# Softmax sums of four heads in one bank, and output tiles one place earlier

### Which function is being tuned?

```python
h = rmsnorm(x, pre_w)
P = h @ w_in                                   # 1024 -> 2816
y_conv = bg * conv3_causal(cg * xc)            # 384 columns
y_pool = pool_linear(trailing_mean(xp) - xp)   # 384 columns, windows 2, 4, 8, 16
y_att  = softmax(q @ k.T / 8) @ v              # 4 heads of 64, k and v from rmsnorm(mem)
y = concat(y_conv * silu(gc), y_pool * silu(gp), y_att * silu(ga)) @ w_out
out = x + rmsnorm(y, post_w)
```

### What was edited?

From the third pass on (c of 2 and more), the sums of all four heads go into one PSUM bank, 32 equal rows for each head, by eight matmuls with 32 columns of ones, issued behind the second pair's value matmuls. One Ln and one Exp on ScalarE then make all reciprocals of the pass. VectorE's product of a pair, once one instruction over 128 partitions, becomes four over 32 partitions each. The result of both pairs goes to R[1]. Also, from the fourth pass on the output tiles of the pass before stand one place earlier: y0 behind the q blocks, y1 behind the gates, y2 ahead of the attention, y3 ahead of the bg blocks (in the last pass y2 and y3 stay behind bg). The orders on ScalarE and VectorE and the loads of the residual follow.

```diff
@@ -48,19 +48,23 @@
     order += [("s", 1, 1, 1), ("in", "cg0", 1), ("y", 0, 0), ("in", "cg1", 1), ("attn", 1, 0), ("in", "cg2", 1)]
     order += [("attn", 1, 1), ("y", 0, 1), ("in", "bg0", 1), ("in", "bg1", 1), ("in", "bg2", 1), ("y", 0, 2)]
     for c in range(2, nch):
-        more = c + 1 < nch
+
+        ys = [("y", c - 1, i) for i in range(4)]
         order += blocks("xp", 3, c)
         if c == 2:
             order += [("y", 0, 3)]
-        order += blocks("q", 2, c) + blocks("gp", 3, c)
-        order += blocks("gc", 3, c) + blocks("ga", 2, c) + [("y", c - 1, 0)]
+        order += blocks("q", 2, c)
+        if c > 2:
+            order.append(ys.pop(0))
+        order += blocks("gp", 3, c) + blocks("gc", 3, c) + blocks("ga", 2, c) + [ys.pop(0)]
         order += [("s", c, 0, 0), ("in", "xc0", c), ("s", c, 0, 1), ("in", "xc1", c)]
-        order += [("s", c, 1, 0), ("in", "xc2", c), ("s", c, 1, 1), ("y", c - 1, 1)]
+        order += [("s", c, 1, 0), ("in", "xc2", c), ("s", c, 1, 1)]
+        if c + 1 < nch:
+            order.append(ys.pop(0))
         order += [("attn", c, 0), ("in", "cg0", c), ("attn", c, 1), ("in", "cg1", c), ("in", "cg2", c)]
-        if more:
-            order += [("y", c - 1, 2)] + blocks("bg", 3, c) + [("y", c - 1, 3)]
-        else:
-            order += blocks("bg", 3, c) + [("y", c - 1, 2), ("y", c - 1, 3)]
+        if c + 1 < nch:
+            order.append(ys.pop(0))
+        order += blocks("bg", 3, c) + ys
     order += [("y", nch - 1, i) for i in range(4)]
     return order
 
@@ -125,8 +129,9 @@
             for i in range(2):
                 take(("s", s[1], (s[2] * 2 + i) * 2 + s[3]))
         elif s[0] == "attn":
-            take(("o", s[1], s[2]))
-            take(("d", s[1], s[2]))
+            take(("o", s[1], s[2]), 1 if s[1] < 2 else 4)
+            if s[1] < 2 or s[2] == 1:
+                take(("d", s[1], s[2]))
         elif s[0] == "y":
             if s in (("y", nch - 2, 3), ("y", nch - 1, 0), ("y", nch - 1, 1), ("y", nch - 1, 3)):
                 ring_pair(s)
@@ -430,12 +435,20 @@
                         ins = e.matmul(ps[i * 64:(i + 1) * 64, bo, :], lhsT=v_sb[:, mb, h * 64:(h + 1) * 64],
                                        rhs=E[:, h * 2 + mb, :], start=(mb == 0), stop=(mb == 1))
                 ins.then_inc(s_fill[bo])
-                bd = take(("d", c, p))
-                for i in range(2):
-                    for mb in range(2):
-                        ins = e.matmul(ps[i * 64:(i + 1) * 64, bd, :], lhsT=ones_b[:, 0:64],
-                                       rhs=E[:, (p * 2 + i) * 2 + mb, :], start=(mb == 0), stop=(mb == 1))
-                ins.then_inc(s_fill[bd])
+                if c < 2:
+                    bd = take(("d", c, p))
+                    for i in range(2):
+                        for mb in range(2):
+                            ins = e.matmul(ps[i * 64:(i + 1) * 64, bd, :], lhsT=ones_b[:, 0:64],
+                                           rhs=E[:, (p * 2 + i) * 2 + mb, :], start=(mb == 0), stop=(mb == 1))
+                    ins.then_inc(s_fill[bd])
+                elif p == 1:
+                    bd = take(("d", c, 1))
+                    for h in range(4):
+                        for mb in range(2):
+                            ins = e.matmul(ps[h * 32:(h + 1) * 32, bd, :], lhsT=ones_b[:, 0:32], rhs=E[:, h * 2 + mb, :],
+                                           start=(mb == 0), stop=(mb == 1))
+                    ins.then_inc(s_fill[bd])
 
             def out_proj(c, i):
                 b = take(("y", c, i))
@@ -613,6 +626,13 @@
                 evacuate(("d", c, p), R[p][:], AF.Ln)
                 read_out(("d", c, p))
                 e.activation(out=R[p][:], in_=R[p][:], func=AF.Exp, scale=-1.0).then_inc(s_rec)
+
+            def recip_all(c):
+
+                e.wait_ge(s_yta, 2 * c)
+                evacuate(("d", c, 1), R[0][:], AF.Ln)
+                read_out(("d", c, 1))
+                e.activation(out=R[0][:], in_=R[0][:], func=AF.Exp, scale=-1.0).then_inc(s_rec)
 
             def exp_table():
                 e.activation(out=dummy[:, 0:1], in_=eps_col[:], func=AF.Exp)
@@ -721,11 +741,15 @@
                     post_norm(0, 3)
                 for p in range(2):
                     query(c, p)
+                y = 0
+                if c > 2:
+                    post_norm(c - 1, 0)
+                    y = 1
                 silu_table()
                 for name in ["gp0", "gp1", "gp2", "gc0", "gc1", "gc2", "ga0", "ga1"]:
                     gate(name, c)
                 exp_table()
-                post_norm(c - 1, 0)
+                post_norm(c - 1, y)
                 exps(c, 0, 0)
                 conv_in(c, 0)
                 exps(c, 0, 1)
@@ -733,19 +757,24 @@
                 exps(c, 1, 0)
                 conv_in(c, 2)
                 exps(c, 1, 1)
-                post_norm(c - 1, 1)
-                recip(c, 0)
-                recip(c, 1)
+                if c + 1 < NCH:
+                    post_norm(c - 1, y + 1)
+                recip_all(c)
                 if c + 2 < NCH:
                     input_sumsq(c + 2, 0)
                 for j in range(3):
                     tap(c, j)
-                post_norm(c - 1, 2)
+                if c + 1 < NCH:
+                    post_norm(c - 1, y + 2)
                 if c + 2 < NCH:
                     for i in range(1, 4):
                         input_sumsq(c + 2, i)
                     input_rstd(c + 2)
-                post_norm(c - 1, 3)
+                if c == 2:
+                    post_norm(1, 3)
+                if c + 1 == NCH:
+                    post_norm(c - 1, 2)
+                    post_norm(c - 1, 3)
             for i in range(3):
                 post_norm(NCH - 1, i)
             last_post_norm()
@@ -901,11 +930,22 @@
             def attn_out(c, p):
                 yt_free(c)
                 b = filled(("o", c, p))
-                e.wait_ge(s_rec, 2 * c + p + 1)
-                e.tensor_tensor(out=R[p][:], in0=ps[:, b, :], in1=R[p][:], op=ALU.mult).then_inc(s_read[b])
+                if c < 2:
+                    e.wait_ge(s_rec, 2 * c + p + 1)
+                    e.tensor_tensor(out=R[p][:], in0=ps[:, b, :], in1=R[p][:], op=ALU.mult).then_inc(s_read[b])
+                else:
+                    e.wait_ge(s_rec, c + 3)
+                    e.wait_ge(s_yta, 2 * c + p)
+                    for i in range(2):
+                        h = 2 * p + i
+                        for k in range(2):
+                            r = slice(64 * i + 32 * k, 64 * i + 32 * k + 32)
+                            e.tensor_tensor(out=R[1][r, :], in0=ps[r, b, :], in1=R[0][32 * h:32 * h + 32, :],
+                                            op=ALU.mult).then_inc(s_read[b])
                 read_out(("o", c, p))
                 read_out(("in", "ga%d" % p, c))
-                e.tensor_tensor(out=YT[c % 2][:, 6 + p, :], in0=R[p][:], in1=sga[c % 2][p][:], op=ALU.mult).then_inc(s_yta)
+                res = R[p] if c < 2 else R[1]
+                e.tensor_tensor(out=YT[c % 2][:, 6 + p, :], in0=res[:], in1=sga[c % 2][p][:], op=ALU.mult).then_inc(s_yta)
 
             def post(c, i):
                 t = 4 * c + i
@@ -993,33 +1033,37 @@
                 conv_gate(1, j)
             post(0, 2)
             for c in range(2, NCH):
-                if c > 2:
-                    post(c - 2, 3)
+                if c == 3:
+                    post(1, 3)
                 if c + 1 < NCH:
                     for i in range(4):
                         input_scale(c + 1, i)
                 if c == 2:
                     post(0, 3)
+                y = 0
+                if c > 2:
+                    post(c - 1, 0)
+                    y = 1
                 pool_chain(c, 0)
                 pool_chain(c, 1)
                 pool_chain(c, 2)
                 if c + 1 < NCH:
                     turned(c + 1)
-                post(c - 1, 0)
-                post(c - 1, 1)
+                post(c - 1, y)
+                if c + 1 < NCH:
+                    post(c - 1, y + 1)
                 attn_out(c, 0)
                 conv_u(c, 0)
                 attn_out(c, 1)
                 conv_u(c, 1)
                 conv_u(c, 2)
                 conv_tap1(c)
+                conv_tap0(c)
                 if c + 1 < NCH:
-                    post(c - 1, 2)
-                conv_tap0(c)
+                    post(c - 1, y + 2)
                 for j in range(3):
                     conv_gate(c, j)
-                if c + 1 == NCH:
-                    post(c - 1, 2)
+            post(NCH - 2, 2)
             post(NCH - 2, 3)
             for i in range(4):
                 last_post(i)
@@ -1108,12 +1152,14 @@
                 store(0, i)
             for c in range(2, NCH + 1):
                 store(c - 2, 3)
+                if c > 2 and c < NCH:
+                    load_residual(c - 1)
                 if c + 1 < NCH:
```

(4 more changed lines are left out.)

### What did one profiled run look like?

One profiled execution on the slowest core, in us unless ns is written; L12 is line 12 of the kernel. 1 busy time (PEld: TensorE's weight loads), 2 busy tenths in 40 slices (PEclk: granted clock), 3 DMA queues, 4 the chain that ended last, 5 costly groups with the idle time before them and its releaser, 6 DMA issues.

```text
span 493.4 us, 8159 instructions; the slowest of 8 cores (487.9 to 493.4 us)
## 1 busy us (share of the span) xinstructions
PE 468.8 (95%) x2319; PEld 211.0 (43%) x2319; DVE 334.3 (68%) x501; ACT 270.9 (55%) x529; POOL 34.7 (7%) x85
## 2 busy tenths in 40 slices
PE   2859999999999999999999999999999999999995
PEld 2425655334444344443444344443444344443442
DVE  3423288498978657972898658882898648762986
ACT  5164594685544756447644756447644653447344
POOL 6800000010001000000001000000001000000000
PEclk9897999999999999999999999999999999999999
DMA  7999999508218911691129511691129111501124
GB/s 191 202 188 178 168 173 248 216 2 246 97 43 191 321 46 43 138 326 50 43 90 235 226 48 44 130 333 49 44 83 228 62 56 44 205 10 43 44 86 171
DMA packets 45133, 65.85 MB, mean 133 GB/s; under 512 B 27817, under 2 KB 31010, under 8 KB 45090
## 3 DMA queue, kind: packets, MB, share of 16 engines
q1 hardware_dynamic: 39392, 55.35, 36.3%
q0 software_dynamic: 5360, 8.91, 12.6%
q10 hardware_dynamic: 338, 1.06, 0.6%
HBM read 51.16 MB, written 16.78 MB: 138 GB/s over the span
## 4 chain that ended last, share of the span: by engine, by line
PE 85%; DMA 5%; DVE 3%; issue 2%; ACT 2%; DVEq 0%; SPq 0%; ACTq 0%
PE ps_all L352 56%; PE ps_all L453 21%; DMA xin<-x 5%; PE ps_all L418 2%; PE ps_all L430 2%; PE ps_all L436 1%; DVE ta L895 1%; DVE ta L889 1%; PE ps_all L462 1%; PE ps_all L315 1%; PE ps_all L336 1%; DVE tpost L918 1%; ACT junk L519 1%; ACT xr L668 0%; DVE hb L805 0%
## 5 line engine op out<-in xcount | busy, mean ns | idle before, releaser
L352 PE MATMUL ps_all<-xT,w_in_sb 128*128 128x512 bf16 x1352 | 302.7, 379 | 0.0
L352 PEld LDWEIGHTS ps_all<-xT,w_in_sb 128*128 128x128 bf16 x1352 | 129.2, 98 | 160.7 <-issue 14.7
L453 PE MATMUL ps_all<-w_out_sb,YT 128*128 128x512 bf16 x496 | 111.5, 379 | 1.0 <-DVE tpost L918 1.0
L918 DVE SCALAR_TENSOR_TENSOR tpost<-ps_all,rstd_y,postw_bc 128x1024 f32<-128x1024 f32 x28 | 35.9, 1282 | 70.1 <-ACT rstd_y L527 69.9
L453 PEld LDWEIGHTS ps_all<-w_out_sb,YT 128*128 128x128 bf16 x496 | 47.9, 98 | 59.9 <-issue 3.3
L519 ACT ACTIVATE junk<-ps_all 128x1024 bf16<-128x1024 f32 (+1 forms) x33 | 32.9, 998 | 69.2 <-PE ps_all L453 68.5
L519 ACT ACTIVATE junk<-xin 128x1024 bf16<-128x1024 f32 x32 | 33.7, 1054 | 18.1 <-DMA xin<-x 16.8
L859 DVE SCALAR_TENSOR_TENSOR sB<-sA,wcol 128x525 f32<-128x525 f32 (+1 forms) x48 | 36.5, 760 | 5.4 <-DVE sA L855 0.5
L923 DVE TENSOR_TENSOR xr<-tpost,xr 128x1024 f32<-128x1024 f32 x28 | 34.3, 1225 | 4.8 <-DVE tpost L918 4.8
L805 DVE TENSOR_SCALAR hb<-xin,rstd_in 128x1024 bf16<-128x1024 f32 x32 | 22.7, 759 | 21.4 <-ACT rstd_in L527 21.4
L514 ACT ACTIVATE E<-ps_all 128x512 bf16<-128x512 f32 x64 | 35.0, 608 | 0.0
(11 more groups left out here) (96 smaller groups left out, 377.8 us busy)
## 6 DMA issues: line engine op xcount, KB each, us to landing
xin<-x SPq DMA_DIRECT2D x30, 512.0 KB, 8.3
xr<-x SPq DMA_DIRECT2D x28, 512.0 KB, 11.1
out<-xr SPq DMA_DIRECT2D x28, 512.0 KB, 2.8
w_in_sb<-w_in POOLq DMA_DIRECT2D x8, 288.0 KB, 48.6
w_in_sb<-w_in POOLq DMA_DIRECT2D x8, 224.0 KB, 13.9
w_in_sb<-w_in POOLq DMA_DIRECT2D x8, 192.0 KB, 28.6
out<-xin SPq DMA_DIRECT2D x3, 512.0 KB, 2.7
w_out_sb<-w_out POOLq DMA_DIRECT2D x5, 256.0 KB, 66.3
```

Source lines behind the costliest of these rows:

```text
L352: ins = e.matmul(ps[:, b, :], lhsT=weights(name, kb), rhs=xT[c % 2][:, kb, :], start=(kb == 0), stop=(kb == KB - 1))
L453: ins = e.matmul(ps[:, b + half, :], lhsT=YT[c % 2][:, kb, i * 128:(i + 1) * 128], rhs=w_out_sb[:, kb, half * 512:(half + 1) * 512], start ...
L918: e.scalar_tensor_tensor(out=tpost[:].rearrange("p (a f) -> p a f", a=2), in0=ps[:, b:b + 2, :], scalar=rstd_y[:, i:i + 1], in1=postw_bc[: ...
```

### How long did it take before?

| | before |
|---|---|
| median of 3 runs | 494.16 us (492.18 to 495.12) |
| the profiled execution: its own time, its span | 494.97 us, 493.4 us |
| spans of the cores | 487.9 to 493.4 us |
| granted TensorE clock of the cores | 0.987 to 0.999 |
| busy: TensorE, VectorE, ScalarE, GpSimd | 95%, 68%, 55%, 7% |
| chain of waits: TensorE, DMA, VectorE, ScalarE | 85%, 5%, 3%, 2% |
| in the chain: L352 (projection), L453 (output tiles), L418 (scores) | 56%, 21%, 2% |

### What did the forecast say?

TensorE, busy 95% of the span, was taken to bound the steady passes. The one loss counted, 0.6 us on each of four passes, 2.4 us in all, went into a forecast of 496.6 us, range 492.5 to 503.

### Faster or slower?

Slower: a run takes 2.8% more time than it did.

| | before | after |
|---|---|---|
| median | 493.61 us (492.18 to 495.12, 4 runs) | 507.86 us (507.47 to 508.42, 4 runs) |
| ratio to before, 95% interval | | 1.0285 (1.0267 to 1.0302) |
| profiled execution: its own time, its span | 494.97 us, 493.4 us | 508.21 us, 506.7 us |
| granted TensorE clock of the cores | 0.987 to 0.999 | 0.980 to 0.992 |

What follows compares the result with a forecast made beforehand.

Steps and rivals of the forecast that it cites:

- TensorE bounds the passes, so any bank that comes late costs: Steady passes: TensorE, busy 95% of the span, sets the time; only its own time can gain, any late buffer costs.
- The eight sum matmuls pair up as before: Sum matmuls on TensorE, each pass: the new eight run two side by side, about 0.86 us a pass, no gain.
- Six more products at 0.68 us: VectorE, each pass: six added products of 0.68 us each, about 4 us more work.
- Two joins on the edge: Third output tile's bank pair and next q0's bank barely ready: 0.6 us on each of four passes, 2.4 us.
- Four passes count: The loss of 0.6 us was put on each of four passes, 2.4 us in all.
- The tail has the order of now: End of the kernel: order stays as before the change; no time was put on it.
- The way to not slower: Joins hold, sums overlap four ways, saving 0.4 us in six passes: 491.8 us; chances 0.10 faster, 0.43 within 0.5%.

### Why was the prediction right in direction and wrong in size?

The prediction was 496.6 us, within 492.5 to 503; it was 507.86. The main cause of the loss is VectorE's product in pieces of 32 partitions, eight instructions a pass where there were two: with one product for each pair, and everything else of the change in place, the kernel took 492.18 us (0.9942 of before, interval 0.9923 to 0.9961), and with nothing but the pieces put into the kernel before it took 511.18 us (1.0324, interval 1.0290 to 1.0358). The step of the prediction that failed most is that it gave the third pass no cost; some 7 us, half of the loss, arose there.

- *TensorE bounds the passes, so any bank that comes late costs.* Right. Its busy time hardly changed (468.8 to 467.9 us); all of the loss is waiting, a slow clock behind a wait, and VectorE's work at the end.
- *The eight sum matmuls pair up as before, about 0.86 us a pass, so nothing is won.* Wrong, in the kernel's favour. In the chain of the kernel after, four value matmuls and the eight sums behind them:

```profile
242.84 0.56 PE ps_all L435 x4
243.40 0.60 PE ps_all L449 x8
```

  Eight sums of 32 columns take 0.60 us where two groups of four of 64 columns took 0.43 us each. That is 0.26 us a pass, 1.6 us in six passes. It fits that the kernel with the rest of the change but without the pieces, 492.18 us, is 1.4 us below the kernel with the new order alone (493.62 us), which is itself level with before (0.9985, interval 0.9968 to 1.0001).
- *Six more products at 0.68 us, about 4 us a pass.* Nearly right: each piece takes as long as the whole product did (0.687 us over 32 partitions, 0.684 us over 128), but from the first product to the first tap VectorE went from 4.7 us to 9.4 us, 4.7 us more, since pieces follow each other 0.71 us apart while the whole product of the second pair started some 0.08 us before the end of the instruction ahead of it. The first taps, to be set against first products at 291.69 us before and 302.47 us after:

```profile
296.43 2.07 DVE L883 SCALAR_TENSOR_TENSOR ta<-U,pcol,ta 128x512 f32<-128x512 f32 x3
311.87 2.07 DVE L912 SCALAR_TENSOR_TENSOR ta<-U,pcol,ta 128x512 f32<-128x512 f32 x3
```

- *Two joins on the edge, 0.6 us in each of four passes, 2.4 us in all* (a join is a place where TensorE needs a bank that VectorE must have read). The mechanism was right, the size about half. The bank pair of the third tile came in time. The bank that the first q block takes did not: I had set 16.4 us from the first product to its release, and it was 16.8; I had started the products 4.7 us behind the output tile ahead of the attention, and it was 5.1, as they now wait for the reciprocals of all four heads (VectorE stands 0.32 us for ScalarE there). So the q block waited 1.2 us, four times, 5.0 us in all; the passes grew by 1.0 to 1.1 us each, 4.1 us together.
- *Four passes count.* This is the step that failed most. The sum holds the four steady passes alone; the third pass, which has the pieces too, stands at nothing, and no reason is given. Its tiles keep the old order on TensorE, but on VectorE the change puts the third tile's post step behind one more group of taps, and with the pieces ahead of it, it is 13.9 us behind the first product instead of 8.3. The fourth tile waits 4.9 us for its banks and then runs partly at the lower clock, 2.2 us more on the slowest core: some 7 us, half of the loss. With whole products this wait is not there; with pieces and the old order it is 3.5 us, so the later place of the post step is some 1.4 us of it.
- *The tail has the order of now,* and so no term in the sum. Right of the order, wrong of the time. In the last pass VectorE has no later pass to catch up in: the pieces end its gates 4.3 us later, and the post steps behind them, which had little idle time between them before, gave back only 1.3 us, 3.0 us net.
- *The way to not slower, joins that hold and sums that overlap four ways, 491.8 us.* The kernel with whole products did much of this: the joins held, the sums were shorter, and it took 492.18 us. That the two times lie so near is in part chance, as the sums saved 0.26 us a pass and not the 0.4 us of the estimate.

The main cause is shown by taking it away and by putting it in alone; put in alone, in the order of before, the pieces cost by another wait, of 2.06 us a pass, for the bank of values that they read. How the loss divides between third pass (6.9 us), steady passes (4.1 us, less 0.8 us of an earlier start) and end (3.0 us) is read from one trace of the slowest core; the waits themselves are as long on the seven others.

### What carries over to other kernels?

Here a product over a quarter of the partitions cost as much as one over all of them (0.687 against 0.684 us), so a layout that saves matmuls or ScalarE work must not be paid for in pieces on an engine that others wait for. Add up the delay from the first touched instruction to every bank release behind it, in each kind of pass: the first one under the change, the steady one and the last one, which had three different delays here. Idle time of an engine is slack only if what ends it does not itself hang on that engine.

### What did the runs show of the hardware?

- Pieces over 32 partitions came 0.71 us apart, whole products 0.60 us behind the instruction before them, with 0.68 to 0.69 us for each. The Trainium skill's page "VectorE: DVE Perf Modes" (section "Two Vector instructions with no wait between them") gives a model in which an instruction is held until all earlier ones have finished if an input starts in another group of 32 partitions than the last input read from the same memory, or its output in another than the last output written there. The spacing here agrees, and so does the first piece of the second pair: in the changed kernel, where it reads reciprocals from partition 64 on, it started 0.04 us behind the end of the instruction ahead of it; with the pieces alone in the kernel before, where it reads them from partition 0 on, it started 0.09 us ahead of that end. No run put the pieces in another order.
- Eight sum matmuls of 32 columns each took 0.60 us in the chain, less than the 0.86 us of eight with 64 columns, although the two matmuls of a head follow each other into the same columns. The Trainium skill's page "TensorE: Matmul & The Clock Gate" (section "Part 3: Packing small matmuls — row/col tiling") says that matmuls in different tiles of the array run at the same time; the trace agrees.
- Behind a wait of 4.9 us the granted clock of the next stretch was 0.61, and 16 matmuls took 5.8 us instead of 3.6; on the eight cores they took 5.0 to 6.4 us. Behind a wait of 1.2 us they took 3.6 us each time. In between, the length of the wait alone did not settle it: with the pieces kept and the output tiles in their old order the slowest core waited 3.14 us in four passes, and the 16 matmuls behind it took 5.30 us in two of them (granted clock 0.67 and 0.68) and 3.61 us in the two others (1.00).
